# A fused transformer kernel: the second and third mixer attention run transposes and value products two steps behind the scores

### Which function is being tuned?

```python
for l in range(DEPTH):
    xn = rmsnorm_2(x, norm_mix[l])
    (qa, ka, va, qb, kb, vb, qc, kc, vc, qi, ki, wi, gates) = jnp.split(xn @ w_in[l], offsets, axis=-1)
    o_a = chunk_band_attention(qa, ka, va, rel_bias_a[l])                  # attention 0
    o_b = diff_attention(rope(qb), rope(kb), vb, lam, lam_init, subln_b[l])  # attention 1
    o_c = dsa_attention(rope(qc), rope(kc), vc, rope(qi), rope(ki), wi, topk)  # attention 2
    ...
# inside 0 and 2, for a block of queries:
sc = jnp.einsum('bqhd,bkhd->bhqk', qn, kn) * scale + bias   # or the top-k mask
p = masked_softmax(sc, valid)
o = jnp.einsum('bhqk,bkhd->bqhd', p, vn)
```

### What was edited?

For both attentions the transposes and the value products move from one step behind the scores to two. Within a step TensorE now does transposes (item s-2), scores (item s), both parts, value products (item s-2); in the two last steps, which have no parts, a tile of the value projection comes first. VectorE normalizes item s-1 right after the maximum of item s, ahead of the weight split and of the top-k rounds. ScalarE copies transposes first in a step. There are 18 steps in place of 17.

```diff
@@ pair_steps_pe
                 parts = step_parts(l, nxt, s)
+                if not parts:
+                    v_pe(l, nxt, 0, s - 16)
+                att["trans_pe"](s)
                 att["scores_pe"](s)
-                for part in parts[:1]:
+                for part in parts:
                     qk_pe(part)
-                if not parts:
-                    v_pe(l, nxt, 0, 0)
-                att["trans_pe"](s)
-                for part in parts[1:]:
-                    qk_pe(part)
-                if not parts:
-                    v_pe(l, nxt, 0, 1)
                 att["pv_pe"](s)
@@ pair_steps_act
+                if s == 16:
+                    v_act(l, nxt, 0, 0)
+                att["pt_act"](s)
                 for part in parts[:1]:
                     qk_copy_act(part)
-                att["pt_act"](s)
                 att["exp_act"](s)
...
-            for i, t in V_TILES:
+            for i, t in V_TILES[1:]:
                 v_act(l, nxt, i, t)
@@ pair_steps_dve
                 att["max_dve"](s)
                 split = [part for part in (step_parts(l, nxt, s - 1) if s else []) if part[5] == 0 and part[4] % 2 == 0]
+                att["norm_dve"](s)
                 for part in split:
                     qk_dve(part)
-                if not split:
-                    for qt, r in rounds[s][:1]:
-                        topk_dve(l, qt, r)
-                att["norm_dve"](s)
-                for qt, r in rounds[s][0 if split else 1:]:
+                for qt, r in rounds[s]:
                     topk_dve(l, qt, r)
@@ mix_attention
-            return pair_attention(("mix", l, b), its, PAIR_P, PAIR_T, BSM, [(0, 1)], (2, 3), (4, 5), 1, 1)
+            return pair_attention(("mix", l, b), its, PAIR_P, PAIR_T, BSM, [(0, 1)], (2, 3), (4, 5), 2, 2)
```

### What did one profiled run look like?

One profiled execution on the slowest core, in us unless ns is written; L12 is line 12 of the kernel. 1 busy time (PEld: TensorE's weight loads), 2 busy tenths in 40 slices (PEclk: granted clock), 3 DMA queues, 4 the chain that ended last, 5 costly groups with the idle time before them and its releaser, 6 DMA issues.

```text
span 3853.3 us, 48717 instructions
## 1 busy us (share of the span) xinstructions
PE 3738.0 (97%) x19696; PEld 2924.3 (76%) x19696; DVE 2062.0 (54%) x3222; ACT 1435.8 (37%) x2373; POOL 86.9 (2%) x135
## 2 busy tenths in 40 slices
PE   7999999999999999999999999999999999999999
PEld 6787888888866657887767677688877666877887
DVE  4554455554543346556886544543379764355444
ACT  4333332222344433334344543422234445443222
POOL 0000000000000000001000000000010000000000
PEclk9999999999999999999999999999999999999999
DMA  6321533333210013333332032233332212323331
GB/s 208 112 86 52 159 109 116 100 120 93 78 46 14 25 58 101 92 98 100 99 96 77 28 115 88 82 101 96 93 114 80 88 55 88 104 72 99 99 99 55
DMA packets 395692, 346.16 MB, mean 90 GB/s; under 512 B 12048, under 2 KB 357648, under 8 KB 395344
## 3 DMA queue, kind: packets, MB, share of 16 engines
q1 hardware_dynamic: 388512, 321.71, 27.4%
q0 software_dynamic: 6960, 21.34, 2.0%
HBM read 330.96 MB, written 2.10 MB: 86 GB/s over the span
## 4 chain that ended last, share of the span: by engine, by line
PE 85%; DVE 9%; ACT 4%; issue 1%; DMA 1%; POOL 0%; DVEq 0%; ACTq 0%; POOLq 0%
PE ps L456 54%; PE ps L467 5%; PE ps L469 4%; PE ps L468 4%; DVE WL L418 2%; PE ps L2555 1%; PE ps L2134 1%; PE ps L2533 1%; PE ps L805 1%; PE ps L2121 1%; ACT WH L410 1%; PE ps L689 1%; PE ps L481 1%; PE ps L3248 1%; PE ps L3249 1%
## 5 line engine op out<-in xcount | busy, mean ns | idle before, releaser
L418 DVE TENSOR_TENSOR WL<-ring,WH 128x2048 fp32r<-128x2048 f32 (+4 forms) x245 | 498.0, 2033 | 346.7 <-ACT WH L410 346.6
L410 ACT CAST WH<-ring 128x2048 fp32r<-128x2048 f32 (+4 forms) x245 | 415.2, 1695 | 413.6 <-PE ps L456 313.9
L456 PE MATMUL ps<-MH,WH 128*128 128x512 f32 x976 | 381.6, 391 | 10.4 <-DVE WL L418 10.4
L456 PE MATMUL ps<-ML,WH 128*128 128x512 f32 x976 | 381.2, 391 | 0.0
L456 PE MATMUL ps<-MH,WL 128*128 128x512 f32 x976 | 380.9, 390 | 0.0
L456 PE MATMUL ps<-IH,WH 128*128 128x512 f32 (+1 forms) x892 | 330.5, 370 | 7.4 <-DVE modv L838 3.2
L456 PE MATMUL ps<-IL,WH 128*128 128x512 f32 (+1 forms) x892 | 327.0, 367 | 0.0
L456 PE MATMUL ps<-IH,WL 128*128 128x512 f32 (+1 forms) x892 | 326.3, 366 | 0.0
L467 PE MATMUL ps<-MH,WH 128*128 128x512 f32 x768 | 322.3, 420 | 0.0
L469 PE MATMUL ps<-MH,WL 128*128 128x512 f32 x768 | 302.2, 393 | 0.0
L468 PE MATMUL ps<-ML,WH 128*128 128x512 f32 x768 | 301.2, 392 | 0.0
(11 more groups left out here) (348 smaller groups left out, 6923.7 us busy)
## 6 DMA issues: line engine op xcount, KB each, us to landing
ring<-in_w_in SPq DMA_DIRECT2D x62, 1024.0 KB, 5.1
ring<-in_w_ada SPq DMA_DIRECT2D x48, 1024.0 KB, 8.0
ring<-in_ffn_w_up SPq DMA_DIRECT2D x88, 512.0 KB, 5.0
ring<-in_w_gu SPq DMA_DIRECT2D x88, 512.0 KB, 5.0
ring<-in_ffn_w_down SPq DMA_DIRECT2D x28, 768.0 KB, 5.0
ring<-in_w_down SPq DMA_DIRECT2D x28, 768.0 KB, 4.4
ring<-in_gla_w_in SPq DMA_DIRECT2D x24, 512.0 KB, 3.9
arena_m<-arena_m POOLq DMA_DIRECT2D x72, 128.0 KB, 2.9
```

The costliest lines, as they stand in the source:

```text
L410: nc.scalar.copy(split_slot(key, WH), raw_slot(key)).then_inc(act_done, mark("act", ("rounded", k)))
L418: nc.vector.tensor_tensor(split_slot(key, WL), raw_slot(key), split_slot(key, WH).bitcast(F32), ALU.subtract).then_inc(dve_done, mark("dve ...
L456: m = nc.tensor.matmul(out, l, r, start=(i == 0), stop=(i == len(pairs) - 1))
```

### What were the times without the change?

| what | value |
|---|---|
| median time, three runs | 3855.74 us (3851.25 to 3858.41) |
| the profiled execution: time, span | 3855.14 us, 3853.3 us |
| granted TensorE clock, mean | 0.994 |
| PE (TensorE matmul) busy | 3738.0 us, 97% of the span |
| PEld (weight load) busy | 2924.3 us, 76% |
| DVE (VectorE) busy | 2062.0 us, 54% |
| ACT (ScalarE) busy | 1435.8 us, 37% |

### Did it help?

The kernel needs nearly the same time, 0.43% more.

The changed kernel took 3871.14 us (median of five runs, 3868.24 to 3875.99) against 3855.74 us, which is a median of five runs too: a ratio of 1.0043, with a 95% interval of 1.0029 to 1.0057. It is slower by 15.4 us.

A forecast was written before the change was run, and what follows sets the result against it. The prediction took TensorE to bound the kernel where the change acts. Its terms, -3 + 6 + 8 = +11 us, were rounded to +9 us, 3865 us, with a range from 3850 to 3880 us.

The forecast's parts named there:

- TensorE bounds these attentions: In a stretch of attention 2 TensorE is busy 30.00 of 30.00 us; a longer lag can win only its few waits.
- The waits of the transposes for the normalization go: Mixer attentions: transposes waited 3.1 us in all for the normalization; the longer lag was to win these, -3 us.
- The order within a step: Each step: scores after transposes add up to 0.23 us, joining parts returns some; 0.1 us over 64 steps, +6 us.
- The two last steps of each attention: Steps 16 and 17: value products wait for ScalarE's copy, 1.1 us for 512 keys, 0.9 for 384; four attentions, +8 us.
- The other way out: Rival: joining the parts saves 0.2 us net over 64 steps, -13 us, about 3848 us; faster by over 0.2%: chance 0.20.

### Why was the prediction right, and where its terms were off?

The prediction said slower, by 9 us, and the kernel was slower by 15 us in the medians (0.43%), inside the stated range, which reached from 3850 to 3880 us and so held no change at all as well. TensorE was busy for 97% of the span before and after, and the change put its work into a worse order. The times of the two attentions given here reach from the first scores of attention 0 to the first scores of attention 1, both layers together: 418.6 us before, 436.6 us changed. The main cause is the drained end of each attention: in the last two steps value products stand directly behind transposes, and TensorE waits for ScalarE's copy eight times, 8.4 us in all. With the ends undone on both engines (a tile of the value projection between the two, and ScalarE's cast after the last step) the two attentions took 428.5 us in place of 436.6 us. Next come the order within a step and a late normalization. By the rows the order costs as much as the ends, 8 us, but undoing it alone won only 1.5 us, because TensorE's waits for biased scores and for the copy then grew by 7.2 us.

- *TensorE bounds these attentions, so a longer lag can win hardly anything.* Right. With the longer lag, and every order but one of ScalarE's put back (it still copies transposes first in a step), the kernel took 3857.4 us against 3852.9 us: no gain, and a small loss of 0.16%.
- *The waits of the transposes for the normalization go, -3 us.* Wrong, and it is the step that failed. The 3.1 us were those of the weight-load queue, read from a line that adds weight loads and matmuls; no matmul had waited, so there was nothing to win. And the change made such waits: item s is now normalized one step later, behind bias and maximum of the next item, and in the attention that shares VectorE with the top-k rounds and weight splits (attention 0) four transposes waited 4.0 us. With VectorE's order of before these waits were gone and attention 0 took 4.5 us less in the two layers. The prediction looked at TensorE's order alone and took a longer lag to mean more slack for VectorE; since the normalization was moved by one step too, it did not.
- *The order within a step costs 0.1 us, +6 us.* Right, and slightly small. Four items took 20.34 us in place of 19.83 us, 0.13 us per step, or 8 us over 64 steps; with the old order put back they took 19.87 us. Four transposes take 0.59 us to the next group where they took 0.36 us between two parts, as the cross attention had shown beforehand, and joining the parts gives back less than half of the 0.23 us. The Trainium skill (TensorEngine Tiling (Array Packing), "Key Properties") states that a change of tiling mode drains TensorE. In these rows value products load 128x64 weights, scores 64x128 and the rest 128x128, so a step had three such changes and now has four; the added 0.23 us agrees with that, but no run here tells a drain from another cost of the neighbourhood.
- *The two last steps of each attention cost 1.1 and 0.9 us, +8 us.* Right: 1.16 and 0.94 us, 8.4 us in all.
- *The other way out: joined parts save more than the short groups cost.* No; they save some, but the transposes' new place costs about twice that.

Part of the nearness is luck. The waits of the transposes were put 7 us too low (-3 us forecast, +4 us measured) and the order 2 us too low, and the sum of +11 us was lowered to +9 us without a row for it; the terms as measured add up to 20.4 us, and the kernel lost less than that.

These terms, 8.4 + 8 + 4.0 = 20.4 us, are also more than the 18.0 us that the two attentions lost. Part of the gap is the clock at the start of the top-k attention (attention 2), which fell in both layers of the kernel before and in one of the changed kernel. The changed kernel's attention 2 took 111.8 us in the layer where the clock fell and 109.1 us in the other, 2.7 us less; in the kernel before, the two layers differ by 1.1 us although the clock fell in both. So 1.6 to 2.7 us is an estimate of the clock's part; what is left was not traced.

### What carries over to other kernels?

Where one engine is busy all the time, a longer software pipeline has nothing to hide; look at the matmul waits alone, without those of the weight-load queue, before counting on them, and then ask what the last steps look like when their fillers are gone. A producer that moves by as many steps as its consumer gains no slack: check the instruction order of the engine that shares it. When a fix wins less than the wait that it removes, look for what else the same edit had advanced; here a cast that came about 8 us earlier freed a weight slot about 6 us earlier, and the load that followed met the small transfers of the next stage.

### What did the runs show of the hardware?

The second scores of the top-k attention wait 3.3 to 3.4 us for VectorE in both kernels, and what comes after that wait differs from one profile to another. Changed kernel, stretches of 5 us, after the wait in layer one and in layer two (the granted clock is the third number from the end):

```profile
2010.00:2015.00 5.00, 1.68 (x7) 0.72 (x5) 4.16 (x8) 0.70 (x4) 0.00 (x0) 0.82 0.12 44
2015.00:2020.00 5.00, 5.00 (x14) 3.82 (x13) 4.13 (x6) 2.97 (x7) 0.00 (x0) 0.50 0.00 0
...
3037.00:3042.00 5.00, 1.74 (x8) 1.12 (x6) 4.88 (x9) 0.00 (x0) 0.00 (x0) 1.00 0.38 143
3042.00:3047.00 5.00, 4.87 (x23) 3.31 (x24) 4.17 (x7) 4.40 (x11) 0.00 (x0) 1.00 0.00 0
```

After nearly the same idling TensorE was granted half its clock, 1.2 GHz, in layer one, and kept 2.4 GHz in layer two, and the attention took 111.8 us in the first and 109.1 us in the second. In the kernel before the clock fell to 0.50 in both layers; of the eight kernels profiled here two kept the full clock, each in layer two alone. A stretch with such a wait in it is not comparable to within 2 or 3 us without a look at its clock.

The other unexpected thing is how much a 1 MB load slows small transfers that start while it runs: eight transfers of 128 KB landed in 4.3 us (median) beside it, in 2.9 to 3.0 us when they did not meet it so fully, and through VectorE's chain that made TensorE wait 1.7 us more in layer one.
